# Second feed-forward network of a hybrid decoder step: the 24 down-projection tiles of a gate pass moved to its last 24 steps

### What is the reference?

```python
def swiglu(x, w_gate, w_up, w_down):
    return (jax.nn.silu(x @ w_gate) * (x @ w_up)) @ w_down

def decoder_layer(x, ...):
    h = x + 0.5 * swiglu(rmsnorm(x, ffn1_norm), ffn1_w_gate, ffn1_w_up, ffn1_w_down)
    ...
    h = h + 0.5 * swiglu(rmsnorm(h, ffn2_norm), ffn2_w_gate, ffn2_w_up, ffn2_w_down)
    return h, new_re, new_im, new_buf
# D_MODEL = 1024, D_FF = 2816, 1,032 tokens
```

### What was edited?

`TILE_AFTER[n]` is the step of the gate pass (0 to 43) behind which down tile n stands. Before, the 24 entries spread from 5 to 41; after, they are the steps 20 to 43, one tile each.

```diff
-TILE_AFTER = [5 + 38 * n // TILES for n in range(TILES)]
+TILE_AFTER = [20 + n for n in range(TILES)]
```

### What did one profiled run look like?

One profiled execution on the slowest core, in us unless ns is written; L12 is line 12 of the kernel. 1 busy time (PEld: TensorE's weight loads), 2 busy tenths in 40 slices (PEclk: granted clock), 3 DMA queues, 4 the chain that ended last, 5 costly groups with the idle time before them and its releaser, 6 DMA issues.

```text
span 1968.4 us, 31210 instructions
## 1 busy us (share of the span) xinstructions
PE 1903.2 (97%) x12141; PEld 1882.4 (96%) x12141; DVE 1081.3 (55%) x1913; ACT 500.8 (25%) x921; POOL 503.2 (26%) x584
## 2 busy tenths in 40 slices
PE   7999999999999999999999999899999999999998
PEld 6999999999999999999998998899999999999997
DVE  6556555554545456432777365645564556455646
ACT  5331111111121212342011335322232223222323
POOL 3378200000000000310996012123242323232320
PEclk8999999999999999699999998999999999999999
DMA  4122211112121211028111900111111111111112
GB/s 149 42 65 81 62 34 42 54 32 64 32 64 32 64 32 54 12 82 127 33 43 43 225 17 11 49 54 44 49 46 58 44 49 47 56 43 49 48 48 89
DMA packets 152057, 111.53 MB, mean 57 GB/s; under 512 B 7266, under 2 KB 144034, under 8 KB 151828
## 3 DMA queue, kind: packets, MB, share of 16 engines
q1 hardware_dynamic: 151220, 106.95, 19.5%
q0 software_dynamic: 736, 3.19, 0.6%
HBM read 97.03 MB, written 13.09 MB: 56 GB/s over the span
## 4 chain that ended last, share of the span: by engine, by line
PE 44%; DVE 7%; issue 2%; SPq 2%; DMA 1%; POOL 1%; ACT 0%; DVEq 0%; POOLq 0%; ACTq 0%
PE bank_pair L842 9%; PE bank_pair L844 9%; PE bank_pair L843 8%; PE bank_down L842 5%; PE bank_down L844 5%; PE bank_down L843 5%; DVE U_lo L2147 1%; DVE T L2082 1%; DVE HL L2200 1%; SPq L711 1%; DMA CB<-ca_scratch 1%; DVE HR L2168 1%; DVE HR L2195 0%; POOL U_lo L2615 0%; PE bank_pair L932 0%
## 5 line engine op out<-in xcount | busy, mean ns | idle before, releaser
L842 PE MATMUL bank_pair<-XH,WH 128*128 128x344 f32 x1440 | 467.4, 325 | 14.3 <-POOL XL L2364 4.8
L844 PE MATMUL bank_pair<-XH,WL 128*128 128x344 f32 x1440 | 463.3, 322 | 0.0
L843 PE MATMUL bank_pair<-XL,WH 128*128 128x344 f32 x1440 | 463.3, 322 | 0.0
L1822 DVE SCALAR_TENSOR_TENSOR HT<-bank_down,HT 128x344 f32<-128x344 f32 x518 | 267.1, 516 | 331.2 <-PE bank_down L844 331.1
L842 PEld LDWEIGHTS bank_pair<-XH,WH 128*128 128x128 f32 x1440 | 273.4, 190 | 19.9 <-POOL XL L2364 8.5
L844 PEld LDWEIGHTS bank_pair<-XH,WL 128*128 128x128 f32 x1440 | 273.5, 190 | 0.0
L843 PEld LDWEIGHTS bank_pair<-XL,WH 128*128 128x128 f32 x1440 | 273.4, 190 | 0.0
L2158 DVE SCALAR_TENSOR_TENSOR HT<-bank_down,HT 128x344 f32<-128x344 f32 x264 | 135.8, 515 | 209.8 <-PE bank_down L844 209.2
L842 PE MATMUL bank_pair<-XHM,U_hi 128*128 128x344 f32 x720 | 233.4, 324 | 17.5 <-DVE U_lo L2147 15.3
L844 PE MATMUL bank_pair<-XHM,U_lo 128*128 128x344 f32 x720 | 231.4, 321 | 0.0
L843 PE MATMUL bank_pair<-XLM,U_hi 128*128 128x344 f32 x720 | 231.0, 321 | 0.0
(11 more groups left out here) (300 smaller groups left out, 3325.0 us busy)
## 6 DMA issues: line engine op xcount, KB each, us to landing
RAW<-in_ffn_w_gate SPq DMA_DIRECT2D x22, 512.0 KB, 5.6
RAW<-in_ffn_w_up SPq DMA_DIRECT2D x22, 512.0 KB, 6.5
RAW<-in_ffn_w_down SPq DMA_DIRECT2D x22, 512.0 KB, 3.5
RAW<-in_w_in SPq DMA_DIRECT2D x16, 512.0 KB, 4.0
DQ_raw<-in_ffn_w_down SPq DMA_DIRECT2D x29, 256.0 KB, 2.7
AST<-in_ffn_w_gate SPq DMA_DIRECT2D x22, 256.0 KB, 2.9
U_raw<-in_ffn_w_up SPq DMA_DIRECT2D x22, 256.0 KB, 2.9
U_raw<-in_ffn_w_gate SPq DMA_DIRECT2D x22, 256.0 KB, 2.9
```

The source lines that it names most:

```text
L842: pe.matmul(out, wh, xh, start=first, stop=False)
L843: pe.matmul(out, wh, xl, start=False, stop=False)
L844: return pe.matmul(out, wl, xh, start=False, stop=last)
L1822: ins = dve.scalar_tensor_tensor(ht, tile, scale, ht, ALU.mult, ALU.add)
```

### What were the times without the change?

| what | value |
|---|---|
| time, median of 3 runs | 1954.61 us (1954.4 to 1956.43) |
| the profiled execution's own time | 1970.34 us |
| its span | 1968.4 us |
| mean granted TensorE clock, share of full speed | 0.978 |
| TensorE busy (PE) | 1903.2 us, 97% of the span |
| VectorE busy (DVE) | 1081.3 us, 55% |
| GpSimd busy (POOL) | 503.2 us, 26% |
| ScalarE busy (ACT) | 500.8 us, 25% |

### What did the forecast say?

The prediction took TensorE to bound the second FFN. A 4.8 us stop, less 0.47 covered by step 26, leaves 4.3 us in each of ten gate passes, 43 us: 1998 us, 1986 to 2010, chance of slower 0.94.

### What happened to the run time?

New time over old: 1.0322, so slower.

The change takes 2018.5 us (2014.48 to 2019.55), the kernel before 1954.51 us beside it: a ratio of 1.0322, 95% interval 1.0303 to 1.0341, or 64 us slower.

What follows compares the result with a forecast made beforehand.

Steps and rivals of the forecast that it cites:

- TensorE stops at step 26 of each of ten gate passes: Second FFN: tile 6 needs tile 4's add, which stands behind VectorE's low part, so TensorE stops until the quarter has come.
- 4.3 us a stop, 43 us in all: Stop at step 26: 4.8 us from the sixth tile's end, of which step 26 covers 0.47; ten gate passes.
- the forecast's terms: Stop at step 26: landing 2.7 us, high part 0.62, low part 0.68, tile 4's add 0.52, four hand-offs about 0.3.
- In the rest of the pass VectorE's adds have 1.42 us for each tile and step, so I expect little more.: Gate pass outside the stop: a step's three matmuls 0.47 us and a tile's six 0.95; little further loss expected.
- the wait of 1.00 us for a low weight part: TensorE in V1b, ahead of the first tile in both versions: the change leaves this wait alone.
- The rival: Freed first half lets VectorE come early, hiding the quarter's chain and removing each pass's 1.00 us wait: 1945 us; faster 0.03.

### Why the direction was right and the size too small

The main cause: the change put a load's trigger behind the instruction that waits for the load. Each of ten gate passes carries 24 down tiles (counted from 0 here), and their weights come in quarters of six tiles. The last quarter is loaded into the ring slot that comes free when the sixth tile of the pass, tile 5, is done. Moving the tiles to steps 20 to 43 puts that tile at step 25. VectorE, which runs in program order, turns to the quarter's low part before that, at the end of the product of steps 20 to 23, with the adds of tiles 4 and 5 still behind it. TensorE needs the add of tile 4 for tile 6, so it stands still until load, high part, low part and add are through: 43.9 us in ten stops, and 17.4 us more because the matmuls behind each stop run at the lower clock. With that one VectorE instruction moved behind the adds of steps 28 to 31, and all tiles left on steps 20 to 43, the kernel took 1959.91 us, beside 1955.58 us for the kernel before; the change takes 2018.5 us. That is nearly the whole loss, undone by order alone.

- Forecast: TensorE stops at step 26 of each of ten gate passes, for the add of tile 4. Right: the trace after has ten new waits for these adds, and none of that length in the kernel before.
- Forecast: 4.3 us a stop, 43 us in all. Right in sum: 4.19 to 4.67 us, 43.9 us. Two terms missed in opposite directions, so that the sum is this close is partly luck. The load took 2.88 us on average to land, not 2.7; what comes behind the landing, less step 26, took 1.51 us in every stop, where the forecast's terms give 1.65. So the landing alone sets how the stops differ: 2.68 to 2.78 us in six, 3.01 to 3.16 us in four. Another 256 KB load is issued 0.41 us behind it in all ten, so that load alone does not explain the slower four; no run shows what does.
- Forecast: "In the rest of the pass VectorE's adds have 1.42 us for each tile and step, so I expect little more." This is the step that failed. The reason given looks at VectorE alone. The sum ended where the stop ended, and put the slower matmuls behind it at nothing. In fact they start 0.29 us apart instead of 0.157 us, at a granted clock of 0.57 over the next 4 us in the stop looked at, which costs 1.6 to 2.5 us a pass and 17.4 us in ten. Stops and slow matmuls together are 61.3 us; a stop is counted from the modelled end of the matmul before it, 0.32 us behind its start, where without a stop the next would have started after 0.157 us, so each costs some 0.16 us more: 62.9 of the 64 us. The two profiled executions bear this out: from a wait of 3.77 us that both have at the start of the first gate pass, to the end, they take 701.07 us before (from 1267.33) and 763.92 us after (from 1253.68), 62.9 us more.
- That this second term is the clock was tried: with 27 unused matmuls per pass in place of the stop the kernel took 1999.14 us, 19.4 us less than the change, at a granted clock of 1.00 behind them. At 0.157 us each they take 4.24 us, where a stop takes 4.55 us from start to start, less the 0.157 us, so at most some 3 us of the 19.4 come from a shorter wait; the rest goes with the clock. The Trainium skill, page "TensorE: Matmul & The Clock Gate", section "HAM oscillation — how this bites in real kernels", describes the pattern: a wait for a transfer between bursts of matmuls lets the array fall back to half its rate, so that the next burst starts slowly and the cost comes on top of the wait. The traces agree: 17.4 us on top of 43.9.
- Forecast: the wait of 1.00 us for a low weight part, ahead of the tiles in the second product, V1b, stays. Right for nine of the ten gate passes, 0.99 to 1.00 us in both kernels; in the first it was 2.57 us before and 2.44 after. The clock does not fall behind the short one: the starts around it lie 1.31 us apart, with the granted clock at 1.00 behind it, so the wait that the forecast read showed nothing of what a longer one costs.
- The rival, in which the freed first half lets VectorE come early and the kernel falls to 1945 us, did not happen. VectorE was early, idle for 6.03 us ahead of its sums of the product before the tiles, but the load that it needs is triggered by the sixth tile, and it then waited 6.15 us for the quarter.

The price of the missing term could be read in the trace of the kernel before, in a pass that the forecast did not look at. In the first gate pass TensorE waits that 3.77 us and then 2.57 us for low weight parts, and behind both the matmuls start 0.29 us apart:

```profile
1267.33 0.43 PE L842 MATMUL bank_pair<-XHM,U_hi 128*128 128x344 f32 x1 [3.77 <-DVE U_lo L2147]
...
1268.24 0.49 PE L843 MATMUL bank_pair<-XLM,U_hi 128*128 128x344 f32 x1
1268.52 0.49 PE L844 MATMUL bank_pair<-XHM,U_lo 128*128 128x344 f32 x1
...
1273.30 0.42 PE L842 MATMUL bank_pair<-XHM,U_hi 128*128 128x344 f32 x1 [2.57 <-DVE U_lo L2147]
...
1275.22 0.49 PE L843 MATMUL bank_down<-HL,DQH 128*128 128x344 f32 x1
1275.50 0.49 PE L844 MATMUL bank_down<-HH,DQ_lo 128*128 128x344 f32 x1
```

Counted as the distances between starts over 0.2 us in the next 8 us, less 0.157 us each, the matmuls behind the second wait cost 1.6 us more than at full clock. Ten times that is 16 us, beside the 17.4 us measured.

The density of the tiles, one behind every step, is not a cause: with the low part moved, TensorE's waits for adds are 3.2 us in the whole kernel. With the tiles on steps 18 to 41, and the low part where it was, the stops shrink to 1.33 to 1.95 us and the kernel takes 1977.99 us: what counts is how far the sixth tile lies ahead of the low part.

### What carries over to other kernels?

When work is moved, look for the instruction on another engine that waits, in program order, for something the moved work triggers (here a ring slot that comes free), and move it too; an in-order engine that waits holds up everything behind it, also what the bottleneck needs. When a forecast holds a stop of TensorE of several microseconds, add a term for the matmuls behind it at the lower clock, taken from a place in the trace where TensorE restarts after a wait of like length, in another pass if need be. The even spread of tiles hid a chain from load to add of some 5 us; the dense one came within some 4 us of it only with the waiting instruction moved away from the trigger.

### What did the hardware show beyond that?

Filling a stop with useless matmuls of the same form made the kernel faster: 1999.14 us against 2018.5 us. Of the shorter stops, with the tiles two steps earlier, nine of 1.33 to 1.58 us were followed by full clock and the one of 1.95 us by 0.71 and 0.57 in the next two stretches; with each of the ten stops of 4.19 us or more the clock fell. The runs do not tell what, besides its length, set the one apart.

In eight of the ten long stops the granted clock was still 1.00 while TensorE stood still and fell only behind the restart: 1.00 from 1637.1 to 1642.4, with the first matmul of tile 6 at 1641.99, then 0.50 from 1642.6 to 1645.7. These cost 1.60 to 1.63 us each. In the first two it had fallen to 0.50 during the stop already, and the matmuls behind them cost 2.46 and 1.95 us more.
